# A hybrid attention and MoE block: the first stage in another order, and the residual kept in a DRAM accumulator

### What does this kernel compute?

```python
u = rms_norm(h, attn_norm_g)                      # 16 meta tokens ahead of 1024 frames
z = u @ w_in + b_in                               # q, k, v, pool input, two gate maps
ya = swa_sink_attention(q, k, v, sinks, rel_bias) @ w_attn_out
yp = pool_mixer(p, valid, pool_w, pool_scale) @ w_pool_out
g = sigmoid(gz)
h = h + (g[:, :, 0] * ya + g[:, :, 1] * yp) @ w_o
h = h + hier_moe(rms_norm(h, ffn_norm_g), ...)    # 16 experts, 2 of one group per token
y = rms_norm(h, final_norm_g)                     # meta tokens dropped
```

### What was edited?

- First stage: the loads come in another order (two tiles of x, the identity alone, the meta tokens, then more x). VectorE squares tile 1, the Sqrt table is touched early, and the statistics are made in three groups. The remainders of the two first weight blocks are made by VectorE before the u remainders. The first bank (352 columns) of blocks 0 and 1 is multiplied while the first half of u is split, the other two banks while the second half is.
- The bias store and reads move from SyncE's queue to GpSimd's.
- Each h tile is stored to `acc_scratch` as it is made. The expert results are scattered there with an add in the DMA. The last stage reads one row for each token into h, with no additions.

```diff
 sync:
-            sp.dma_start(cst[:], A["consts"]).then_inc(consts_in, 16)
-            for i in range(4):
-                sp.dma_start(x_in[:, i, :], A["x"][i]).then_inc(x_loaded[i], 16)
+            load_x(0)
+            load_x(1)
+            sp.dma_start(cst[:, C_ID:C_ID + P], A["consts"][:, C_ID:C_ID + P]).then_inc(ident_in, 16)
+            sp.dma_start(meta_in[:], A["meta"]).then_inc(meta_loaded, 16)
+            load_x(2)
+            load_x(3)
             load_block(A["w_seq"][0], 0, 0)
+            sp.dma_start(par[:], A["params"]).then_inc(params_in, 16)
             load_block(A["w_seq"][1], 1, 1)
+            for i in range(4, TT):
+                load_x(i)
...
-            sp.wait_ge(rel_copied, 1)
-            sp.dma_start(rel_d.ap().rearrange("q h n -> h q n"), bc(rel_sb[:], 1, CHUNK)).then_inc(rel_stored, 16)
-            sp.wait_ge(rel_stored, 16)
-            for ver in range(3):
...
+            def store_h(i):
+                sp.wait_ge(h_ready, i + 1)
+                sp.dma_start(acc_d.ap()[i * P:(i + 1) * P, :], h[:, i, :]).then_inc(h_stored, 16)
...
-                sp.dma_start(y_g[:, i, :, :], y_d.ap()[0:2 * SEQ, :].rearrange("(c i p) n -> i p c n", c=2, i=TT)[i]).then_inc(yg_in[i], 16)
+                sp.dma_start(h[:, i, :], acc_d.ap()[i * P:(i + 1) * P, :]).then_inc(acc_in[i], 16)
 tensor:
+            def proj_part(s, k, c):
+                return product(bk(3 * s + c)[:, 0:WIDE[c + 1] - WIDE[c]], s, k, (u_hi[:, k, :], u_lo[:, k, :]),
+                               slice(WIDE[c], WIDE[c + 1]), k == 0, k == KT - 1)
...
+            for k in range(KT):
+                pe.wait_ge(u_hi_ready, k + 1)
+                pe.wait_ge(u_lo_ready, k + 1)
+                if k + 4 < KT:
+                    turn_u(0, k + 4, 4 + k)
+                for s in range(2):
+                    proj_part(s, k, 0)
...
+            pe.wait_ge(u_scaled, TT)
+            turn_u(1, 0, 6)
+            turn_u(1, 1, 7)
+            pe.wait_ge(meta_ready, 1)
+            for k in range(KT):
+                pe.wait_ge(u_hi_ready, KT + k + 1)
+                pe.wait_ge(u_lo_ready, KT + k + 1)
+                if k + 2 < KT:
+                    turn_u(1, k + 2, 6 + k % 2)
+                for c in (1, 2):
+                    last = proj_part(0, k, c)
+            last.then_inc(proj_done, 1)
+            pe.wait_ge(rel_copied, 1)
+            for k in range(KT):
+                for c in (1, 2):
+                    last = proj_part(1, k, c)
+            last.then_inc(proj_done, 1)
 vector:
+            scale_x(2)
+            scale_x(3)
+            keep_lo(0, 0)
...
+            keep_lo(1, 1)
+            for k in range(KT):
+                u_lo_step(0, k, 4 + k % 4)
...
+            scale_x(6)
+            scale_x(7)
+            for k in range(KT):
+                u_lo_step(1, k, 6 + k % 2)
...
-            def add_experts(a, b):
-                for i in range(a, b):
-                    dve.wait_ge(y_summed, i + 1)
-                    v.tensor_tensor(h[:, i, :], h[:, i, :], y_g[:, i, 0, :], ALU.add).then_inc(h_sum, 1)
 gpsimd:
+            pool.wait_ge(rel_copied, 1)
+            pool.wait_ge(sumsq_v, 1)
+            pool.wait_ge(sumsq, 8)
+            g.dma_start(rel_d.ap().rearrange("q h n -> h q n"), bc(rel_sb[:], 1, CHUNK)).then_inc(rel_stored, 16)
+            pool.wait_ge(rel_stored, 16)
+            for ver in range(3):
...
-                g.indirect_dma_start(y_d.ap(), bass.IndirectOffsetOnAxis(ap=dest_s[:, s:s + 1], axis=0),
-                                     y_sb[:, s, :], None).then_inc(y_stored[s], 16)
+                g.indirect_dma_start(acc_d.ap(), bass.IndirectOffsetOnAxis(ap=dest_s[:, s:s + 1], axis=0),
+                                     y_sb[:, s, :], None, compute_op=ALU.add).then_inc(y_stored[s], 16)
...
+            pool.wait_ge(h_stored, 16 * (TT + 1))
...
-            for i in range(TT):
-                pool.wait_ge(yg_in[i], 16)
-                g.tensor_tensor(y_g[:, i, 0, :], y_g[:, i, 0, :], y_g[:, i, 1, :], ALU.add).then_inc(y_summed, 1)
```

More of the change, by code:

```diff
@@ L138, in build @@
         junk = at("junk", [P, D], F32, T0)
+        junk_v = at("junk_v", [P, D], F32, T0 + 4096)
         z = at("z", [P, NPROJ, STREAM], F32, Z0)
@@ L241, in build @@
         sig_d = nc.dram_tensor("sig_scratch", (NGATE, P, SEQ), F32, kind="Internal")
[L243 removed]
+        acc_d = nc.dram_tensor("acc_scratch", (SEQ + P, D), F32, kind="Internal")
         consts_in, params_in, rest_in, relw_in = sem("consts_in"), sem("params_in"), sem("rest_in"), sem("relw_in")
@@ L253, in build @@
         u_scaled, u_turned, u_hi_ready, u_lo_ready = sem("u_scaled"), sem("u_turned"), sem("u_hi_ready"), sem("u_lo_ready")
+        ident_in, sumsq_v, st_ready, q_zeroed = sem("ident_in"), sem("sumsq_v"), sem("st_ready"), sem("q_zeroed")
+        meta_turned, meta_hi_ready, meta_lo_ready = sem("meta_turned"), sem("meta_hi_ready"), sem("meta_lo_ready")
         proj_done, proj_read0, proj_read1 = sem("proj_done"), sem("proj_read0"), sem("proj_read1")
@@ L259, in build @@
         vm_turned, vm_ready = sem("vm_turned"), sem("vm_ready")
-        q_ready, v_ready, k_ready, k_meta_ready, q_zeroed = (
-            sem("q_ready"), sem("v_ready"), sem("k_ready"), sem("k_meta_ready"), sem("q_zeroed"))
+        q_ready, v_ready, k_ready, k_meta_ready = (
+            sem("q_ready"), sem("v_ready"), sem("k_ready"), sem("k_meta_ready"))
         scored, v_turned, v_copied = sem("scored"), sem("v_turned"), sem("v_copied")
@@ L284, in build @@
         y_stored = [sem(f"y_stored{i}") for i in range(2)]
-        yg_in = [sem(f"yg_in{i}") for i in range(TT)]
-        gfin_in, h_sum, last_ss, out_ready = sem("gfin_in"), sem("h_sum"), sem("last_ss"), sem("out_ready")
-        y_summed = sem("y_summed")
+        acc_in = [sem(f"acc_in{i}") for i in range(TT)]
+        gfin_in, h_stored, last_ss, out_ready = sem("gfin_in"), sem("h_stored"), sem("last_ss"), sem("out_ready")
         out_stored = [sem(f"out_stored{i}") for i in range(4)]
@@ L318, in _, with load_x @@
         def _(sp):
-            sp.dma_start(cst[:], A["consts"]).then_inc(consts_in, 16)
-            for i in range(4):
+            def load_x(i):
                 sp.dma_start(x_in[:, i, :], A["x"][i]).then_inc(x_loaded[i], 16)
-            sp.dma_start(par[:], A["params"]).then_inc(params_in, 16)
-            for i in range(4, TT):
-                sp.dma_start(x_in[:, i, :], A["x"][i]).then_inc(x_loaded[i], 16)
+            load_x(0)
+            load_x(1)
+            sp.dma_start(cst[:, C_ID:C_ID + P], A["consts"][:, C_ID:C_ID + P]).then_inc(ident_in, 16)
             sp.dma_start(meta_in[:], A["meta"]).then_inc(meta_loaded, 16)
+            load_x(2)
+            load_x(3)
             def load_block(src, m, s):
@@ L333, in _ @@
             load_block(A["w_seq"][0], 0, 0)
+            sp.dma_start(par[:], A["params"]).then_inc(params_in, 16)
             load_block(A["w_seq"][1], 1, 1)
+            for i in range(4, TT):
+                load_x(i)
             sp.dma_start(rel_w[:], A["rel_bias"]).then_inc(relw_in, 16)
             sp.dma_start(rel_oh[:], A["rel_onehot"]).then_inc(relw_in, 16)
+            sp.dma_start(cst[:, P:NCONST], A["consts"][:, P:NCONST]).then_inc(consts_in, 16)
             sp.dma_start(pool_w[:], A["pool_w"]).then_inc(rest_in, 16)
-            sp.wait_ge(rel_copied, 1)
-            sp.dma_start(rel_d.ap().rearrange("q h n -> h q n"), bc(rel_sb[:], 1, CHUNK)).then_inc(rel_stored, 16)
-            sp.wait_ge(rel_stored, 16)
-            for ver in range(3):
[L345 to L352, removed]
             def load_blocks(a, b):
@@ L364, in _ @@
             load_blocks(NPROJ + NGATE + 2, NBLK)
+            def store_h(i):
+                sp.wait_ge(h_ready, i + 1)
+                sp.dma_start(acc_d.ap()[i * P:(i + 1) * P, :], h[:, i, :]).then_inc(h_stored, 16)
+                if i == 0:
+                    sp.dma_start(acc_d.ap()[SEQ:SEQ + P, :], h[:, i, :]).then_inc(h_stored, 16)
             for i in range(TT):
@@ L371, in _ @@
                 sp.dma_start(raw[:, m % 2, :], A["x"][i]).then_inc(blk_loaded[m % 2], 16)
+                if i >= 1:
+                    store_h(i - 1)
+            store_h(TT - 1)
             sp.wait_ge(tiles_known, 1)
@@ L410, in _ @@
             mm = nc.tensor.matmul
-            pe.wait_ge(consts_in, 16)
+            pe.wait_ge(ident_in, 16)
             def keep_warm(n):
@@ L420, in _, with turn_u @@
             keep_warm(WARM)
-            n = 0
-            for hf in range(2):
+            def turn_u(hf, k, b):
                 for i in range(4):
[L424 to L440, removed]
+                    last = nc.tensor.transpose(bk(b)[:, i * P:(i + 1) * P],
+                                               u_tok[:, 4 * hf + i, k * P:(k + 1) * P], ident)
+                last.then_inc(u_turned, 1)
             def product(dst, s, k, wk, cols, first, last_):
@@ L448, in product @@
```

(186 more changed lines are left out.)

13 lines of the change are left out of this document (1 added, 12 removed).

### What did one profiled run look like?

One profiled execution on the slowest core, in us unless ns is written; L12 is line 12 of the kernel. 1 busy time (PEld: TensorE's weight loads), 2 busy tenths in 40 slices (PEclk: granted clock), 3 DMA queues, 4 the chain that ended last, 5 costly groups with the idle time before them and its releaser, 6 DMA issues.

```text
span 970.2 us, 14322 instructions
## 1 busy us (share of the span) xinstructions
PE 841.6 (87%) x4247; PEld 703.5 (73%) x4248; DVE 447.7 (46%) x721; ACT 387.4 (40%) x623; POOL 194.3 (20%) x245
## 2 busy tenths in 40 slices
PE   4789999999999999999979998759989899999600
PEld 4689998687777777588868887747777688778400
DVE  3611222443243333255563222654677756666368
ACT  6411113564555554221132111124577556556322
POOL 0002922011011100000000000021443334344180
PEclk8899999999999999999999999688999999999955
DMA  6141111122112111643302121065789977876284
GB/s 251 21 127 44 44 43 44 43 87 87 52 77 86 65 65 66 270 167 130 141 33 98 76 87 44 1 229 183 282 303 366 340 267 264 290 290 240 107 346 173
DMA packets 42885, 143.79 MB, mean 148 GB/s; under 512 B 5944, under 2 KB 8152, under 8 KB 42856
## 3 DMA queue, kind: packets, MB, share of 16 engines
q1 hardware_dynamic: 30168, 96.74, 28.0%
q0 software_dynamic: 7056, 25.69, 7.1%
q10 hardware_dynamic: 5632, 20.97, 5.7%
HBM read 113.48 MB, written 29.92 MB: 148 GB/s over the span
## 4 chain that ended last, share of the span: by engine, by line
PE 72%; DVE 11%; DMA 7%; ACT 4%; issue 4%; SPq 1%; ACTq 1%; POOL 0%; POOLq 0%; DVEq 0%
PE bank L446 12%; PE bank L447 12%; PE bank L448 12%; PE bank L652 6%; PE bank L654 5%; PE bank L653 5%; PE bank L598 3%; PE bank L600 3%; PE bank L599 3%; DMA ew_raw<-w_gu 3%; PE bank L496 2%; PE bank L646 2%; PE bank L613 2%; DMA rel_scratch<-rel_sb 1%; DVE h L1339 1%
## 5 line engine op out<-in xcount | busy, mean ns | idle before, releaser
L446 PE MATMUL bank<-u_hi,w_hi 128*128 128x512 f32 (+2 forms) x496 | 182.9, 369 | 6.9 <-DVE w_lo L994 2.9
L447 PE MATMUL bank<-u_lo,w_hi 128*128 128x512 f32 (+2 forms) x496 | 180.5, 364 | 0.0
L448 PE MATMUL bank<-u_hi,w_lo 128*128 128x512 f32 (+2 forms) x496 | 179.3, 362 | 0.0
L1286 DVE TENSOR_TENSOR ew_lo<-ew_raw,ew_hi 128x1024 f32 (+1 forms) x96 | 112.3, 1221 | 35.2 <-ACT ew_hi L903 35.1
L903 ACT ACTIVATE ew_hi<-ew_raw 128x1024 f32 (+1 forms) x96 | 94.6, 1054 | 39.2 <-DVE idx L1275 26.1
L446 PEld LDWEIGHTS bank<-u_hi,w_hi 128*128 128x128 f32 x496 | 94.8, 191 | 19.0 <-ACT z L759 3.1
L994 DVE TENSOR_TENSOR w_lo<-raw,w_hi 128x1024 fp32r<-128x1024 f32 x34 | 47.8, 1405 | 127.2 <-ACT w_hi L718 127.1
L448 PEld LDWEIGHTS bank<-u_hi,w_lo 128*128 128x128 f32 x496 | 94.8, 191 | 11.1
L447 PEld LDWEIGHTS bank<-u_lo,w_hi 128*128 128x128 f32 x496 | 94.9, 191 | 10.0
L652 PE MATMUL bank<-ew_hi,x_hi 128*128 x192 | 82.1, 427 | 12.6 <-DVE x_lo L1290 11.2
L653 PE MATMUL bank<-ew_lo,x_hi 128*128 x192 | 78.8, 410 | 0.0
(11 more groups left out here) (230 smaller groups left out, 1555.6 us busy)
## 6 DMA issues: line engine op xcount, KB each, us to landing
ew_raw<-w_gu SPq DMA_DIRECT2D x64, 512.0 KB, 5.7
raw<-w_seq SPq DMA_DIRECT2D x34, 512.0 KB, 3.3
ew_raw<-w_d SPq DMA_DIRECT2D x32, 512.0 KB, 7.4
sig_scratch<-sig ACTq DMA_DIRECT2D x16, 512.0 KB, 2.7
sig<-sig_scratch ACTq DMA_DIRECT2D x8, 1024.0 KB, 5.0
y_g<-y_scratch SPq DMA_DIRECT2D x8, 1024.0 KB, 12.0
x_in<-x SPq DMA_DIRECT2D x8, 512.0 KB, 8.2
wo_raw<-w_o SPq DMA_DIRECT2D x1, 4096.0 KB, 15.0
```

What stands on the lines that cost most here:

```text
L446: mm(dst, wh, hi[:, cols], start=first, stop=False)
L447: mm(dst, wh, lo[:, cols], start=False, stop=False)
L448: return mm(dst, wl, hi[:, cols], start=False, stop=last_)
L1286: v.tensor_tensor(w[1], ew_raw[:, c, :], w[0].bitcast(F32), ALU.subtract).then_inc(ew_lo_ready, 1)
```

### What were the times without the change?

| | before |
|---|---|
| time, median of 3 runs (lowest to highest) | 971.28 us (970.77 to 971.62) |
| the profiled execution's own time, and its span | 972.29 us, 970.2 us |
| TensorE busy, mean granted clock | 841.6 us (87%), 0.935 |
| VectorE, ScalarE, GpSimd busy | 447.7, 387.4, 194.3 us |
| DMA over the span | 143.79 MB, 148 GB/s |
| chain that ended last | PE 72%, DVE 11%, DMA 7%, ACT 4%, issue 4% |

### Faster or slower?

Change in run time: -2.6%.

| | before | after |
|---|---|---|
| time, median (lowest to highest) | 971.45 us (970.77 to 972.48), 4 runs | 946.01 us (943.40 to 948.09), 4 runs |
| ratio to before | | 0.9736, 95% interval 0.9709 to 0.9763 |
| the profiled execution's time, and its span | 972.29 us, 970.2 us | 945.36 us, 943.4 us |
| mean granted clock of TensorE | 0.935 | 0.944 |

The kernel became 25.4 us faster. That is less than the forecast of 40 us, and outside the forecast range of 918 to 944 us.

What follows compares the result with a forecast made beforehand. At the start it took VectorE's remainders and the bias DMAs ahead of block 2, not TensorE, as the bound; the middle stages as TensorE-bound. 971.3 - 20 (first stage) - 24 (tail) + 4 (expert stage) = 931 us, range 918 to 944.

Steps and rivals of the forecast that it cites:

- The first stage, forecast 20 us: Start of the kernel: both first blocks end at 45 us and block 2's load isn't behind the bias, saving 20 us.
- the projections would start early: First stage: VectorE can start on halves at about 14 us; before, projections began only after the last remainder, 36.9 us.
- a third of the two first blocks would hide in the splitting of u: First stage: a third of two blocks of about 25 us hides in VectorE's work, most of block 0's other columns too.
- block 2 would no longer wait for a load that stood behind the bias store: First stage: block 2's load, starting at 59.5 us before, no longer stands behind the bias in SyncE's queue.
- the end of the two blocks, put at 45 us: First stage: VectorE ends near 33 us, block 1's remaining 48 matmuls follow in 8 us; both blocks end at 45 us.
- that end near 33 us: First stage, VectorE's work: 16 remainders of 0.66 us, four late scalings of about as much, two block remainders of 1.1 us.
- The last stage, forecast over 24 us: Tail: without 1 MB gathers and GpSimd's sums, 512 KB reads at about 1.3 us a tile end over 24 us sooner.
- I add 4 us for weights that land later, and for the last accumulate.: Expert stage: each of 24 scatters reads 512 KB more with DMA busy 0.78; later weights and last accumulate cost 4 us.
- The rival of a scatter over 13 us: Expert stage: gathers fall behind, every tile loses 2 to 3 us, ending at 990 us; chance of slower 0.03.

Runs made afterwards that it cites:

- a second trace: The changed kernel run once more, unedited, beside the kernel with both engines' register loads early: 945.79 us, ratio 0.9722.
- four traces without the add: Kernel before (971.45 us); only the first stage's new order and bias DMAs (953.55); changed kernel with plain scatter (932.12); that with GpSimd later at gathers (930.01).
- the one that adds: Changed kernel, accumulating scatters kept, with only TensorE's register load for the down projection made earlier: 940.35 us, ratio 0.9641.
- the plain one: Changed kernel with the scatter's add left out, plus a GpSimd memset of about 0.6 us ahead of each loop gather: 930.01 us, ratio 0.9550.

### Why the kernel gained 25 us and not 40

The main cause of the gain is two independent savings, at the start and at the end. The main cause of the shortfall is that a scatter that adds in the DMA costs 13.9 us here, where 4 us were forecast: without the add the kernel takes 932.1 us instead of 946.0.

**The first stage, forecast 20 us: the mechanism right, the gain a little less.** The forecast said that the projections would start early, that a third of the two first blocks would hide in the splitting of u, and that block 2 would no longer wait for a load that stood behind the bias store. All three are in the trace: block 2 follows at 49.6 us instead of 65.4, and the first scores are 17.3 us earlier. With this part alone the kernel took 953.6 us, against 973.1 for the kernel before, measured beside it. The step that was mis-sized is the end of the two blocks, put at 45 us: it came 4.6 us later. The forecast let VectorE's work set it and had that end near 33 us (its own terms, added up from 14 us, give 29.4). The last remainder ended at 40.9 us. TensorE was busy for all but 1.2 us from 18.0 to 49.6 us, with the products, with the turning of u between them (0.44 us for four), and at the lower clock (1.2 GHz, 0.51 granted) from 19.2 to 22.6 us.

**The last stage, forecast over 24 us: right but for its size, 23.2 measured.** From the first read of the results to the last scaling it took 45.0 us before and 21.8 after, with half the bytes read and no sums.

**The step that failed: "I add 4 us for weights that land later, and for the last accumulate."** That term is 13.9 us by the medians and 13.3 by the traces (9.0 in the expert stage, 4.3 behind it). It named two parts, and there is a third that it left out:

- At the end, 4.3 us. The last scatter lands in 6.1 us instead of 3.4, and it has to wait for the one before it, so it is issued 2.3 us behind the last copy of y instead of 0.8.
- Register loads, which the forecast left out. A register load reads a number of the tile schedule from SBUF; TensorE's stand ahead of the down projection of each tile and VectorE's ahead of its gated product. Those that begin 2.5 to 3.5 us behind the issue of an accumulating scatter take 1.2 to 1.6 us instead of 0.3. With the loads of both engines moved to a quiet moment, the adding scatters kept, the kernel took 938.5 us against 945.8, measured beside it. All of it was gained behind the tenth scatter, where the changed kernel had lost 4.5 us (3.3 in a second trace): that part of the stage went from 137.7 to 132.0 us (134.4 before the change), a tile in it from 9.9 to 9.5 us. So moving the loads gained back at least what the add had cost there. It is not all the stall's: a tile is also 0.16 us shorter than with a plain scatter (9.49 and 9.65 us).
- The other 4.5 us of the stage lie ahead of its tenth scatter, where new experts' weights are waited for, and moving the loads gained none of them: 141.9 us, and 141.8 without the move, where four traces without the add have 132.4 to 136.2. Their cause is open. One candidate is the forecast's own, weights that land later: the w_gu blocks land in 6.1 to 6.7 us in the median with the adding scatters and in 5.4 to 6.1 without, and q0 holds the DMA engines for 39.3% of the stage instead of 24.9% for nearly the same bytes. The other is the clock, granted at 0.89 to 0.91 there with the add and at 0.91 to 0.95 without. It isn't the whole: of the two traces with 0.91, the one that adds took 140.5 us and the plain one 136.2. No run takes the traffic away by itself.

The forecast had looked for the loss in the traffic alone. It took the register loads for free, and the profile counts them in no busy time. The first theory of the loads was wrong as well: I held that GpSimd's longer issue (1.59 us instead of 1.00) pushed the gather's issue onto the loads. With a plain scatter and GpSimd held back by 0.65 us instead, the kernel took 930.0 us, and TensorE's loads stayed short (18.8 us in sum, 18.1 with the plain scatter alone, 30.9 with the add). The long loads go with the accumulating transfer; why it holds them up, no run shows.

The Trainium skill's page "DMA: Bandwidth & Descriptors", in "Latency and other measured facts", puts the floor of such a register load at about 600 ns. This case's trace differs: the median is 0.31 us on TensorE and VectorE, up to 1.6 us behind an accumulating scatter, and the measurement decides. By the page's figure, as an estimate, each load would take about twice as long as the median here.

**The rival of a scatter over 13 us** did not come about: it landed in 6.2 us in the median and 10.3 at the most, and GpSimd's gathers kept up. TensorE waited for one only at the start of the stage, 2.5 us (2.7 before).

A small term: up to the 32 products of the sort matrices, just ahead of the first gather, the kernel had gained 18.5 us (they start at 619.9 us instead of 638.3). They took 7.1 us instead of 5.5, all but their end at the lower clock, and so the gathers began 16.9 us earlier.

### What carries over to other kernels?

An add in a scatter's DMA saves a pass and its reads at the end, but it is paid for at every scatter: price its landing where the scatters wait for each other, and look at what else touches SBUF while it runs. Register loads are in no busy time and no median; read their maxima, and place them where the engine waits anyhow and no such DMA is in flight. When a stage with unchanged work grows by a few per cent, compare the time of one tile in the stretch where the bounding engine is full: there the cause is not hidden by waits for weights. Then look at the rest of the stage too: here half of the stage's loss was ahead of that stretch, and moving the loads did not touch it.

### What did the runs show of the hardware?

- An indirect scatter of 128 rows of 4 KB: GpSimd's issue takes 1.00 us plain and 1.59 us with the add; the last one lands in 3.4 us plain and 6.1 us with the add. The median packet of the last scatter took 0.160 us and 0.328 us.
- Register loads from SBUF by TensorE and VectorE take 0.31 us in the median. With the add, those that begin 2.5 to 3.5 us behind the scatter's issue take 1.34 us in the mean (23 loads; three of ScalarE's 0.67 us), and the long ones mostly end 4.0 to 4.3 us behind it. After a plain scatter a shorter window shows: the loads of TensorE and VectorE that begin 1.5 to 2.0 us behind its issue take 0.84 us in the mean (5 loads), and one of ScalarE's, 1.7 us behind it, took 1.48 us.
- The Trainium skill's page "SBUF — State Buffer", in "SBUF: two separate sides", states that the port pair that VectorE and GpSimd share is an exclusive lock, held for a whole instruction. The trace of the changed kernel agrees in the expert stage: GpSimd's copy of one index column takes 0.19 us alone, and 0.93 us at 821.19 us, while VectorE's remainders (two SBUF inputs) run from 820.86 to 824.36 us. The copy ends at 822.12 us and GpSimd's next operation at 823.27, each just behind the end of one of VectorE's remainders (822.08 and 823.22).
